# Attention trunk on one core: three of four transpose places of a head merged into one group

## The chip, the cores and the metric

The kernel runs on one core of one Trainium2 chip. The metric is the device time of one execution in microseconds (us). Before the change it is 638.24 us, the median of three runs (637.01 to 639.7).

## The reference

A trunk of two layers works on 512 tokens of 1024 features. The first layer mixes tokens by causal forgetting attention with 16 heads of 64 features, the second by a short gated convolution. Each mixer has a SiLU gate and an output projection, norms stand before and after, and behind each layer a gated per-layer embedding is added. The change lies in the attention:

```python
logits = einsum('bqhd,bkhd->bhqk', qi, k) * scale
logits = logits + ci[..., :, None] - c_keys[:, :, None, :]
logits = where(causal, logits, -inf)
probs = softmax(logits, axis=-1)
out = einsum('bhqk,bkhd->bqhd', probs, v)
```

The queries come in four blocks of 128, and all arithmetic is float32 to the reference's accuracy.

## The kernel before

Features lie on the partitions, tokens along the free axis. Float32 products are made of three matmuls on rounded operands (high by high, low by high, high by low): `products`, lines 1056 to 1058. For each operand ScalarE makes the rounded high part and VectorE or POOL (GpSimd) the remainder as the low part.

The program is written by hand, one instruction stream for each engine, tied by semaphores. Each engine executes its own stream in the written order, and so a wait holds up everything behind it on that engine. The attention part is a loop of nine turns, over pairs of heads (two heads of 64 features make one tile of 128). A turn projects q, k, v and z of one pair, and attends for the pair that the turn before projected. Turn 0 only projects, the last turn only attends, and there the output projection's first matmuls fill TensorE instead. The turns 2 to 7 are a hardware loop of three iterations of two turns.

A turn has 16 groups (`GROUPS`). In each, TensorE does six matmuls of the projection (128 x 512 outputs), four groups for one weight tile; in the last turn it is three. Around these the tables of lines 77 to 82 place the attention's steps, and all engines walk the same groups. The eight units u of a turn are the four query blocks of head 0 (u=0 to 3) and of head 1 (u=4 to 7). For a unit with i earlier blocks:

- `SCORE_AT`: TensorE's score matmuls (L1140, L1142), VectorE's logits with their bias (`score_logits`, L781), ScalarE's exponential (`score_exp`, L534). One group later VectorE normalises (`normalise`, L788 and L790), which signals `prob_ready`.
- `TRANSPOSE_AT`: TensorE transposes the i+1 key blocks of the probabilities (L1065) into a PSUM bank; ScalarE rounds them to the high part (`pt_round`, L544), VectorE takes the remainder (`pt_rest`, L796) and signals `tr_free` of that bank.
- `PV_AT`: TensorE multiplies with the values (L1172, L1173) once the remainder of the head's last unit is done. `SUM_AT`: ScalarE copies half of the result (`head_half`, L553), and VectorE adds the other (`head_sum`, L802) a group later.

There are three banks for transposes (`TR_BANKS`), taken in turn, so unit u=3 uses the bank of u=0 and u=7 that of u=4. The four `logit` buffers are free again when their transposes are done. In between stand the projection's own steps: VectorE scales the finished tiles out of PSUM (`scale`, L813, groups 4, 8, 12), ScalarE and VectorE split q (L574 in groups 4 and 5, L842 in groups 5 and 6) and k (L580 in group 8, L850 in groups 9 and 10), and in group 14 the values are transposed as well, into the same three banks. ScalarE casts a weight tile (`weight_hi`, L474) in groups 2, 6, 10 and 14, POOL makes its low part (L416) and adds the causal mask to the bias (L424). SP issues the DMAs that load weights and bias.

TensorE's step in a group, as it was:

```python
if attend and g in TRANSPOSE_AT:
    u = TRANSPOSE_AT[g]
    pe.wait_ge(prob_ready, count(u + 1 - 8, 8, m0, jj))
    wait(pe, tr_free[(USE_T + u) % TR_BANKS], tr_uses(USE_T + u, m0, jj))
    transposes(USE_T + u, ...)
```

Of the kernel before, what the change touches and what calls it, by code (L numbers as in the profile page):

```python
# [74 lines left out]
ACT_G = [2 * KT, 5 * KT]  # L75

SCORE_AT = {0: 0, 1: 1, 2: 2, 3: 3, 6: 4, 7: 5, 8: 6, 9: 7}
TRANSPOSE_AT = {3: 0, 4: 1, 5: 2, 6: 3, 9: 4, 10: 5, 11: 6, 12: 7}
PV_AT = {8: 0, 13: 1}
SUM_AT = {9: 0, 14: 1}  # L80
WEIGHTS_AT = 2
# [13 lines left out]
def wait(eng, sem, count):  # L95

    if not isinstance(count, int) or count > 0:
        eng.wait_ge(sem, count)
# [17 lines left out]
def trunk(nc, xT_in, pT_in, weights, f_in, b_f_in, pre_in, post_in, pe_in, taps_in, outT):  # L116
# [6 lines left out]
    with ctx:  # L123
# [165 lines left out]
        def count(c, per, m0, jj):  # L289
            return c + per * m0 + 2 * per * jj  # L290

        def halved(c, per, m0, jj):
            return (c + per * m0) // 2 + per * jj

        def tr_uses(c, m0, jj):

            return c // TR_BANKS + 9 // TR_BANKS * (m0 + 2 * jj)
# [16 lines left out]
        def causal(pt, i):  # L314

            part = pt[:, i * P:i * P + PT_STEP * (i + 1)]
            return part.rearrange("p (k c) -> p k c", c=PT_STEP)[:, :, 0:P]
# [149 lines left out]
        def _(act):  # L467
# [62 lines left out]
            def score_exp(u, m0, jj):  # L530

                act.wait_ge(logit_ready, count(u + 1 - 8, 8, m0, jj))
                b, n = u % LOGIT_BUFS, (u % TT + 1) * P
                nc.scalar.activation(logit[b][:, 0:n], logit[b][:, 0:n], ACT.Exp, scale=-1.0, bias=nmax[:, b:b + 1],  # L534
                                     accum_out=rsum[:, b:b + 1]).then_inc(exp_done, 1)

            def pt_round(u, m0, jj):
                n = USE_T + 9 * m0 + u
                act.wait_ge(tr_done, count(USE_T + u + 1, 9, m0, jj))
                if u % TT == 0:  # L540

                    wait(act, pv_done, count(u // TT - 2, 2, m0, jj))
                i = u % TT
                nc.scalar.copy(causal(pt_hi, i), ps_tr[n % TR_BANKS][:, 0:(i + 1) * P].rearrange("p (k c) -> p k c", c=P)  # L544
                               ).then_inc(pt_hi_done, 1)
# [9 lines left out]
            def turn(m0, jj, project, attend):  # L555
                m = m0 + 2 * jj
                b = m0 % 2
                s = STEP_QKVZ + 4 * m0
                for g in range(GROUPS):
                    if attend and g in TRANSPOSE_AT:  # L560
                        pt_round(TRANSPOSE_AT[g], m0, jj)
                    if attend and g in SCORE_AT:
                        score_exp(SCORE_AT[g], m0, jj)
                    if g == 1 and attend:

                        act.wait_ge(pj_free[(s - 1) % 2], halved(STEP_QKVZ - 1, 4, m0, jj) + 1)
                        nc.scalar.activation(z_tanh[:], scaled[1][:], ACT.Tanh, scale=0.5
                                             ).then_inc(z_tanh_done, 1)
                    if g in (4, 5) and project:

                        h = g - 4
                        act.wait_ge(pj_free[s % 2], halved(STEP_QKVZ, 4, m0, jj) + 1)
                        for r in range(2):
                            last = nc.scalar.copy(q_hi[b][h][r * DH:r * DH + DH, :], scaled[0][h * DH:h * DH + DH, :])  # L574
                        last.then_inc(q_hi_done, 1)
                    if g == 8 and project:
                        act.wait_ge(pj_free[(s + 1) % 2], halved(STEP_QKVZ + 1, 4, m0, jj) + 1)
                        for h in range(2):
                            own = slice(h * DH, h * DH + DH)
                            last = nc.scalar.copy(k_st[b][h][own, :], scaled[1][own, :])  # L580
                        last.then_inc(k_hi_done, 1)
                    if g == WEIGHTS_AT and not project:
                        weight_hi(SLOT_OUT[0] + 3, SLOT_OUT[0] + 3)
                    if g % 4 == WEIGHTS_AT and project and attend:

                        weight_hi(count(3 + g // 4, 4, m0, jj), 3 + 4 * m0 + g // 4)
                    if attend and g in SUM_AT:
                        head_half(SUM_AT[g], m0, jj)
                    if g == V_AT and project:
                        n = USE_V  # L590
                        act.wait_ge(tr_done, count(USE_V + 1, 9, m0, jj))

                        wait(act, pv_done, count(0, 2, m0, jj))

                        dst = v_st[:].rearrange("p t (a b c) -> p t a b c", a=2, c=DH)
                        src = ps_tr[n % TR_BANKS][:].rearrange("p (t h c) -> p t h c", h=2, c=DH)
                        for h in range(2):
                            last = nc.scalar.copy(dst[:, :, h, h, :], src[:, :, h, :])
                        last.then_inc(v_hi_done, 1)
                    if not attend:  # L600
                        for j in TURN_0_WEIGHTS.get(g, []):
                            weight_hi(3 + j, 3 + j)
                    if attend and g == GROUPS - 1:
                        act.wait_ge(u_ready, m)
                        nc.scalar.copy(act_hi[1][:, bass.ds(m - 1, 1), :], o_u[:].rearrange("p (o c) -> p o c", o=1)
                                       ).then_inc(act_hi_done, 1)
# [134 lines left out]
        def _(dve):  # L741
# [51 lines left out]
            def pt_rest(u, m0, jj):  # L793
                n, i = USE_T + 9 * m0 + u, u % TT
                dve.wait_ge(pt_hi_done, count(u + 1 - 8, 8, m0, jj))
                nc.vector.tensor_tensor(causal(pt_lo, i), ps_tr[n % TR_BANKS][:, 0:(i + 1) * P].rearrange("p (k c) -> p k c", c=P),  # L796
                                        causal(pt_hi, i), ALU.subtract).then_inc(tr_free[n % TR_BANKS], 1)
# [6 lines left out]
            def turn(m0, jj, project, attend):  # L804
# [11 lines left out]
                for g in range(GROUPS):  # L816
# [11 lines left out]
                        score_logits(SCORE_AT[g], m0, jj)  # L828
                    if attend and g - 1 in SCORE_AT:
                        normalise(SCORE_AT[g - 1], m0, jj)  # L830
                    if attend and g in TRANSPOSE_AT:
                        pt_rest(TRANSPOSE_AT[g], m0, jj)
                    if g == 2 and attend:

                        dve.wait_ge(z_tanh_done, m)
# [213 lines left out]
        def _(pe):  # L1049
# [62 lines left out]
            def turn(m0, jj, project, attend):  # L1112
                b = m0 % 2
                for g in range(GROUPS):
                    j = g // 4
                    s = STEP_QKVZ + 4 * m0 + j
                    if attend and g in TRANSPOSE_AT:
                        u = TRANSPOSE_AT[g]
                        pe.wait_ge(prob_ready, count(u + 1 - 8, 8, m0, jj))
                        wait(pe, tr_free[(USE_T + u) % TR_BANKS], tr_uses(USE_T + u, m0, jj))  # L1120
                        transposes(USE_T + u, [logit[u % LOGIT_BUFS][:, k * P:(k + 1) * P] for k in range(u % TT + 1)])
# [6 lines left out]
                    if attend and g in SCORE_AT:  # L1128
                        u = SCORE_AT[g]
# [196 lines left out]
```

## Time and profile before

| what | value |
|---|---|
| median of three runs | 638.24 us (637.01 to 639.7) |
| the profiled execution | 638.95 us, its span 637.2 us |
| TensorE matmul busy | 627.2 us, 98% of the span |
| VectorE busy | 387.6 us, 61% |
| ScalarE busy | 326.1 us, 51% |
| POOL busy | 300.6 us, 47% |
| transposes of probabilities | 160 instructions, 28.2 us busy |

The span is what the profiler sees of the program; the execution's own time lies 1.75 us above it. Matmuls overlap and their ends are modelled, so TensorE's busy share says little by itself: the start times of its instructions tell what each really took. A row of the timeline gives the start and the duration in us, the engine, the line, the operation, output and inputs, the shapes and how many instructions were merged, and in brackets the idle time of the engine just before it with what ended it. The last turn attends at about 248 to 267 us, the first that attends begins at about 39 us.

### The profile page before, as it was taken

The page shows a single profiled execution, that of the slowest core. Times are in us where ns is not written, and L with a number is a line of the kernel's source. Part 1 is how long each engine was busy: PE and PEld are TensorE (multiplying, and loading weights), DVE is VectorE, ACT ScalarE, POOL GpSimd, SP SyncE. Part 2 cuts the span into 40 slices and gives each one's busy share as a digit, 9 for nine tenths or more (in the row PEclk, how much of TensorE's full clock was granted, in tenths as well). Part 3 has the DMA queues.
Part 4 walks back from the last instruction along what each step waited for, and adds up shares of the span by engine and source line. Part 5 has one row for each costly group of instructions (what it writes and reads, how often), then busy time and mean ns, then how long its engine had stood idle before and what let it go on. Part 6 is the DMA issues. An engine that isn't in the chain of part 4 may idle for free.

```text
span 637.2 us, 9284 instructions
## 1 busy us (share of the span) xinstructions
PE 627.2 (98%) x2928; PEld 516.5 (81%) x2928; DVE 387.6 (61%) x779; ACT 326.1 (51%) x563; POOL 300.6 (47%) x404
## 2 busy tenths in 40 slices
PE   7999999999999999999999999999999999999997
PEld 4887888888888888888787888888888888887886
DVE  5648786787878697645968735342434343367864
ACT  7738566665656576565666633231222222466451
POOL 1876554636455465200357557546544742002470
PEclk9999999999999999999999999999999999999999
DMA  6363333333433333045103323323223331351031
GB/s 206 109 181 137 108 108 112 120 129 112 113 111 121 128 127 108 34 158 173 33 3 105 125 67 111 119 99 106 91 81 117 99 132 67 116 182 66 1 132 67
DMA packets 27161, 68.69 MB, mean 108 GB/s; under 512 B 3568, under 2 KB 10096, under 8 KB 27136
## 3 DMA queue, kind: packets, MB, share of 16 engines
q1 hardware_dynamic: 27136, 68.37, 33.3%
q8 instruction: 14, 0.23, 0.1%
q14 instruction: 11, 0.09, 0.0%
HBM read 66.23 MB, written 2.13 MB: 107 GB/s over the span
## 4 chain that ended last, share of the span: by engine, by line
PE 88%; DVE 3%; POOL 3%; issue 2%; ACT 2%; DMA 1%; SPq 0%; DVEq 0%; POOLq 0%
PE ps_pj L1056 25%; PE ps_pj L1058 24%; PE ps_pj L1057 24%; PE ps_tr L1065 3%; POOL w_lo L416 3%; PE ps_o L1173 2%; PE ps_o L1172 1%; PE ps_tr L1056 1%; PE ps_tr L1058 1%; PE ps_tr L1057 1%; PE ps_sc L1142 1%; PE ps_sc L1140 1%; DMA w_raw<-in_weights 1%; DVE pt_lo L796 1%; PE ps_o L1097 1%
## 5 line engine op out<-in xcount | busy, mean ns | idle before, releaser
L416 POOL TENSOR_TENSOR w_lo<-w_raw,w_hi 128x256 fp32r<-128x256 f32 x316 | 242.3, 800 | 131.6 <-ACT w_hi L474 131.4
L1056 PE MATMUL ps_pj<-act_hi,w_hi 128*128 128x512 f32 (+1 forms) x728 | 287.6, 395 | 0.8 <-issue 0.5
L1058 PE MATMUL ps_pj<-act_hi,w_lo 128*128 128x512 f32 (+1 forms) x728 | 282.5, 388 | 0.0
L1057 PE MATMUL ps_pj<-act_lo,w_hi 128*128 128x512 f32 (+1 forms) x728 | 282.2, 388 | 0.0
L1058 PEld LDWEIGHTS ps_pj<-act_hi,w_lo 128*128 128x128 f32 x728 | 136.7, 188 | 28.4
L1056 PEld LDWEIGHTS ps_pj<-act_hi,w_hi 128*128 128x128 f32 x728 | 136.9, 188 | 27.5 <-issue 2.7
L1057 PEld LDWEIGHTS ps_pj<-act_lo,w_hi 128*128 128x128 f32 x728 | 137.0, 188 | 24.6
L474 ACT CAST w_hi<-w_raw 128x1024 fp32r<-128x1024 f32 x96 | 100.5, 1048 | 91.1 <-DMA w_raw<-in_weights 68.6
L451 POOL TENSOR_TENSOR acc<-acc,sq 128x512 f32<-128x512 f32 x14 | 22.4, 1602 | 115.9 <-ACT sq L630 115.6
L424 POOL TENSOR_TENSOR bias<-bias,future 128x128 f32<-128x128 f32 x64 | 34.3, 567 | 69.8 <-DMA bias<-negc_scratch 69.8
L534 ACT ACTIVATE logit<-logit,nmax 128x128 f32<-128x128 f32 (+1 forms) x64 | 36.0, 563 | 44.6 <-DVE nmax L781 44.4
L913 DVE TENSOR_TENSOR w_lo<-w_raw,w_hi 128x1024 fp32r<-128x1024 f32 x17 | 20.8, 1225 | 25.1 <-ACT w_hi L474 25.1
L796 DVE TENSOR_TENSOR pt_lo<-ps_tr,pt_hi 128x128 fp32r<-128x128 f32 (+1 forms) x64 | 30.6, 481 | 8.1 <-ACT pt_hi L544 7.9
L790 DVE TENSOR_SCALAR logit<-logit,rrec 128x128 f32<-128x128 f32 (+1 forms) x64 | 33.3, 521 | 2.3
L781 DVE CUSTOM_DVE_ANT_0 logit<-ps_sc,bias 128x128 f32<-128x128 f32 (+1 forms) x64 | 31.1, 488 | 2.8 <-PE ps_tr L1065 1.3
L544 ACT CAST pt_hi<-ps_tr 128x128 fp32r<-128x128 f32 (+1 forms) x64 | 26.9, 424 | 6.6 <-PE ps_tr L1065 5.7
L1065 PE MATMUL ps_tr<-ident,logit 128*128 128x128 f32 x160 | 28.2, 274 | 1.1 <-DVE logit L790 1.1
L1033 DVE TENSOR_TENSOR cv_z<-ps_pj,rs 128x512 f32<-128x512 f32 x8 | 5.5, 691 | 38.1 <-PE ps_pj L1058 38.1
L1065 PEld LDWEIGHTS ps_tr<-ident,logit 128*128 128x128 f32 x160 | 20.6, 140 | 8.6 <-DVE logit L790 2.4
L1013 DVE TENSOR_TENSOR cv_w<-ps_pj,cv_c 128x512 f32<-128x512 f32 x8 | 5.5, 692 | 31.1 <-PE ps_pj L1058 31.1
L802 DVE TENSOR_TENSOR o_u<-ps_o,o_half 64x512 f32<-64x512 f32 x16 | 11.0, 688 | 21.9 <-ACT o_half L553 21.7
L842 DVE TENSOR_TENSOR q_lo<-scaled,q_hi 64x512 fp32r<-64x512 f32 x32 | 23.0, 718 | 1.9 <-ACT q_hi L574 1.5
(149 smaller groups left out, 748.3 us busy)
## 6 DMA issues: line engine op xcount, KB each, us to landing
w_raw<-in_weights SPq DMA_DIRECT2D x100, 512.0 KB, 3.4
bias<-negc_scratch SPq DMA_DIRECT2D x16, 256.0 KB, 7.4
bias<-negc_scratch SPq DMA_DIRECT2D x16, 192.0 KB, 6.2
xT<-in_xT SPq DMA_DIRECT2D x8, 256.0 KB, 4.0
bias<-negc_scratch SPq DMA_DIRECT2D x16, 128.0 KB, 4.9
out<-xT SPq DMA_DIRECT2D x7, 256.0 KB, 2.0
bias<-negc_scratch SPq DMA_DIRECT2D x16, 64.0 KB, 3.3
p_in<-in_pT SPq DMA_DIRECT2D x2, 512.0 KB, 4.6
```

The lines of the kernel that those rows point to most:

```text
L416: last = nc.gpsimd.tensor_tensor(w_lo[place % RING][:, tiles], w_raw[stream(place) % RAW][:, tiles], w_hi[place % RING][:, tiles], ALU.sub ...
L424: nc.gpsimd.tensor_tensor(diagonal, diagonal, future[:], ALU.add).then_inc(bias_ready[h], 1)
L474: nc.scalar.copy(w_hi[place % RING][:], w_raw[position % RAW][:]).then_inc(w_hi_done, 1)
L534: nc.scalar.activation(logit[b][:, 0:n], logit[b][:, 0:n], ACT.Exp, scale=-1.0, bias=nmax[:, b:b + 1], accum_out=rsum[:, b:b + 1]).then_in ...
L544: nc.scalar.copy(causal(pt_hi, i), ps_tr[n % TR_BANKS][:, 0:(i + 1) * P].rearrange("p (k c) -> p k c", c=P)).then_inc(pt_hi_done, 1)
L781: nc.vector.tensor_tensor_reduce(out=logit[b][:, 0:n], in0=ps_sc[u % 2][:, 0:n], in1=bias[h][:, i, 0:n], scale=-1.0, scalar=3e38, op0=ALU. ...
L790: nc.vector.tensor_scalar(logit[b][:, 0:n], logit[b][:, 0:n], rrec[:, b:b + 1], None, ALU.mult).then_inc(prob_ready, 1)
L796: nc.vector.tensor_tensor(causal(pt_lo, i), ps_tr[n % TR_BANKS][:, 0:(i + 1) * P].rearrange("p (k c) -> p k c", c=P), causal(pt_hi, i), AL ...
L1056: nc.tensor.matmul(out, w_h, a[0][:, k, tokens], start=k == first, stop=False)
L1057: nc.tensor.matmul(out, w_h, a[1][:, k, tokens], start=False, stop=False)
L1058: end = nc.tensor.matmul(out, w_l, a[0][:, k, tokens], start=False, stop=k == last)
L1065: last = nc.tensor.transpose(ps_tr[n % TR_BANKS][:, t * P:(t + 1) * P], tile, ident[:])
```

## The change

The table `TRANSPOSE_AT` names a list of units for a group instead of one. The units of head 0 were transposed in groups 3, 4, 5 and 6; now u=0, 1 and 2 stand in group 5 and u=3 stays in group 6. For head 1 groups 9, 10, 11 and 12 become group 11 (u=4, 5, 6) and group 12 (u=7). TensorE, ScalarE (`pt_round`) and VectorE (`pt_rest`) go through the list in order.

```diff
-TRANSPOSE_AT = {3: 0, 4: 1, 5: 2, 6: 3, 9: 4, 10: 5, 11: 6, 12: 7}
+TRANSPOSE_AT = {5: [0, 1, 2], 6: [3], 11: [4, 5, 6], 12: [7]}
...
-                    if attend and g in TRANSPOSE_AT:
-                        pt_round(TRANSPOSE_AT[g], m0, jj)
+                    if attend:
+                        for u in TRANSPOSE_AT.get(g, []):
+                            pt_round(u, m0, jj)
...
-                    if attend and g in TRANSPOSE_AT:
-                        pt_rest(TRANSPOSE_AT[g], m0, jj)
+                    if attend:
+                        for u in TRANSPOSE_AT.get(g, []):
+                            pt_rest(u, m0, jj)
...
-                    if attend and g in TRANSPOSE_AT:
-                        u = TRANSPOSE_AT[g]
+                    for u in TRANSPOSE_AT.get(g, []) if attend else []:
                         pe.wait_ge(prob_ready, count(u + 1 - 8, 8, m0, jj))
```

On VectorE, head 1 of the first turn that attends, groups 10 to 12, before (lines of the kernel before; `logit` is the normalising, `pt_lo` the remainder, `o_u` the sum of head 0):

```order
L790 TENSOR_SCALAR logit<-logit,rrec 128x384
L796 TENSOR_TENSOR pt_lo<-ps_tr,pt_hi 128x128
L850 TENSOR_TENSOR k_st<-scaled,k_st 64x512
L788 RECIPROCAL rrec<-rsum 128x1
L790 TENSOR_SCALAR logit<-logit,rrec 128x512
L796 TENSOR_TENSOR pt_lo<-ps_tr,pt_hi 128x2x128
L850 TENSOR_TENSOR k_st<-scaled,k_st 64x512
L802 TENSOR_TENSOR o_u<-ps_o,o_half 64x512
L796 TENSOR_TENSOR pt_lo<-ps_tr,pt_hi 128x3x128
```

and now, in the changed kernel's line numbers:

```order
L791 TENSOR_SCALAR logit<-logit,rrec 128x384
L852 TENSOR_TENSOR k_st<-scaled,k_st 64x512
L789 RECIPROCAL rrec<-rsum 128x1
L791 TENSOR_SCALAR logit<-logit,rrec 128x512
L852 TENSOR_TENSOR k_st<-scaled,k_st 64x512
L803 TENSOR_TENSOR o_u<-ps_o,o_half 64x512
L797 TENSOR_TENSOR pt_lo<-ps_tr,pt_hi 128x128
L797 TENSOR_TENSOR pt_lo<-ps_tr,pt_hi 128x2x128
L797 TENSOR_TENSOR pt_lo<-ps_tr,pt_hi 128x3x128
```

The remainders of u=4 and u=5 moved behind the second `k_st` subtraction and the sum of head 0.

On ScalarE, head 0 of the same turn, from the weight cast of group 2 on, before (`pt_hi` is the rounding, `logit` the exponential, `q_hi` the cast of q):

```order
L474 CAST w_hi<-w_raw 128x1024
L544 CAST pt_hi<-ps_tr 128x128
L534 ACTIVATE logit,rsum<-logit,nmax 128x512
L544 CAST pt_hi<-ps_tr 128x2x128
L574 CAST q_hi<-scaled 64x512 x2
L544 CAST pt_hi<-ps_tr 128x3x128
```

and now:

```order
L474 CAST w_hi<-w_raw 128x1024
L534 ACTIVATE logit,rsum<-logit,nmax 128x512
L575 CAST q_hi<-scaled 64x512 x2
L544 CAST pt_hi<-ps_tr 128x128
L544 CAST pt_hi<-ps_tr 128x2x128
L544 CAST pt_hi<-ps_tr 128x3x128
```

The roundings of u=0 and u=1 moved behind the exponential of u=3 and the first two casts of q.

## Rows read from the trace of the kernel before

**Rows 1.** The page, the chain of work that ended last, share by engine.
```profile
PE 88%; DVE 3%; POOL 3%; issue 2%; ACT 2%; DMA 1%; SPq 0%; DVEq 0%; POOLq 0%
```

**Rows 2.** Timeline of turn 1: start us, us, engine, line, operation, count, [idle <-releaser].
```profile
47.19 1.05 ACT L474 CAST w_hi<-w_raw 128x1024 fp32r<-128x1024 f32 x1 [3.26 <-DMA w_raw<-in_weights]
48.14 0.26 ACT L544 CAST pt_hi<-ps_tr 128x128 fp32r<-128x128 f32 x1
49.35 1.25 ACT L574 CAST q_hi<-scaled 64x512 fp32r<-64x512 f32 x2
50.08 0.66 PE L1065 MATMUL ps_tr<-ident,logit 128*128 128x128 f32 x4 [0.82 <-DVE logit L790]
62.09 0.60 PE L1065 MATMUL ps_tr<-ident,logit 128*128 128x128 f32 x4
62.30 0.90 DVE L850 TENSOR_TENSOR k_st<-scaled,k_st 64x512 fp32r<-64x512 f32 x1
65.63 0.50 PE L1172 MATMUL ps_o<-pt_hi,v_st 128*128 128x512 f32 x1 [0.18 <-DVE pt_lo L796]
```

**Rows 3.** Timeline of the last turn.
```profile
254.03 0.55 PE L1065 MATMUL ps_tr<-ident,logit 128*128 128x128 f32 x3 [0.24 <-DVE logit L790]
262.65 1.48 ACT L544 CAST pt_hi<-ps_tr 128x256 fp32r<-128x256 f32 x3
264.00 1.14 DVE L796 TENSOR_TENSOR pt_lo<-ps_tr,pt_hi 128x384 fp32r<-128x384 f32 x2
265.19 0.50 PE L1172 MATMUL ps_o<-pt_hi,v_st 128*128 128x512 f32 x1 [0.28 <-DVE pt_lo L796]
```

**Rows 4.** Timeline of TensorE in a steady turn, groups 9 to 12.
```profile
146.50 0.29 PE L1065 MATMUL ps_tr<-ident,logit 128*128 128x128 f32 x1
...
147.09 0.39 PE L1056 MATMUL ps_pj<-act_hi,w_hi 128*128 128x512 f32 x1
...
150.07 0.49 PE L1065 MATMUL ps_tr<-ident,logit 128*128 128x128 f32 x3
150.31 0.47 PE L1056 MATMUL ps_pj<-act_hi,w_hi 128*128 128x512 f32 x1
150.63 0.39 PE L1057 MATMUL ps_pj<-act_lo,w_hi 128*128 128x512 f32 x1
...
151.79 0.60 PE L1065 MATMUL ps_tr<-ident,logit 128*128 128x128 f32 x4
...
152.46 0.39 PE L1057 MATMUL ps_pj<-act_lo,w_hi 128*128 128x512 f32 x1
```

**Rows 5.** Timeline of the same turn, groups 4 and 6.
```profile
137.86 1.25 ACT L574 CAST q_hi<-scaled 64x512 fp32r<-64x512 f32 x2 [0.50 <-DVE scaled L813]
...
139.90 0.60 PE L1065 MATMUL ps_tr<-ident,logit 128*128 128x128 f32 x4
```

**Rows 6.** Timeline of VectorE in the same turn, groups 9 to 11.
```profile
147.45 0.69 DVE L781 CUSTOM_DVE_ANT_0 logit<-ps_sc,bias 128x512 f32<-128x512 f32 x1
...
148.26 0.42 DVE L790 TENSOR_SCALAR logit<-logit,rrec 128x384 f32<-128x384 f32 x1
...
148.91 0.68 DVE L850 TENSOR_TENSOR k_st<-scaled,k_st 64x512 fp32r<-64x512 f32 x1
...
150.41 0.41 DVE L796 TENSOR_TENSOR pt_lo<-ps_tr,pt_hi 128x256 fp32r<-128x256 f32 x1
150.85 0.92 DVE L850 TENSOR_TENSOR k_st<-scaled,k_st 64x512 fp32r<-64x512 f32 x1
151.80 0.68 DVE L802 TENSOR_TENSOR o_u<-ps_o,o_half 64x512 f32<-64x512 f32 x1
152.41 0.54 DVE L796 TENSOR_TENSOR pt_lo<-ps_tr,pt_hi 128x384 fp32r<-128x384 f32 x1
```

**Rows 7.** Timeline of ScalarE and POOL in the same turn.
```profile
148.50 0.72 ACT L534 ACTIVATE logit<-logit,nmax 128x512 f32<-128x512 f32 x1
...
149.74 2.36 POOL L424 TENSOR_TENSOR bias<-bias,future 128x128 f32<-128x128 f32 x4 [3.20 <-DMA bias<-negc_scratch]
```

## The prediction

> **What bounds the kernel now.** I read the page's chain of waits first, then the timeline of the attention stretch engine by engine, then the few places where TensorE is released by something. The chain lies 88% on TensorE and 3% on VectorE [rows 1]: a change pays if it takes time out of TensorE's own queue or out of one of its rare waits, and it costs if it makes a new wait there. Nothing that merely rearranges VectorE or ScalarE shows.
>
> In the steady turns TensorE has no wait at all. In all of the attention stretch the timeline marks idle time on it four times: in turn 1 before transposes u=3 (0.82 us) and before the value product of head 1 (0.18 us) [rows 2], and in the last turn before u=2 (0.24 us, on the same kind of release) and before the value product of head 1 (0.28 us) [rows 3]. So what matters is whether the merged transposes are cheaper in TensorE's queue, and whether what they wait for is still early enough.
>
> **The change part by part.** Eight separate places of transposes in a turn become four. The same 20 transposes, 8 roundings (ScalarE) and 8 remainders (VectorE) are issued; no DMA is added or removed, and SP's and POOL's queues keep their order. Eight turns attend, so 16 heads are touched.
>
> *The transposes on TensorE.* Between two places five matmuls take 150.63 to 151.79 = 1.16 us, 0.232 us each [rows 4]. A place costs what passes up to the second matmul behind it, less 0.23 us. For three transposes: 150.63 - 150.07 - 0.23 = 0.33 us. For four: 152.46 - 151.79 - 0.23 = 0.44 us. For one, with two score matmuls in the stretch: 147.09 - 146.50 - 0.46 = 0.13 us [rows 4]. That is 0.11 us for each transpose and about 0.01 us for a place, so the two of the second block cost some 0.22 us. Apart: 0.13 + 0.22 + 0.33 = 0.68 us; six in a row by the same slope 0.66 us. Gain 0.02 us a head, **-0.3 us** over 16. Bounds: 0, and 0.09 us for each of the 32 places that go (the matmul right behind three transposes is followed after 150.63 - 150.31 = 0.32 us, not 0.23 [rows 4]), that is -2.9 us. I take the value by the slope, since rows with one, three and four all lie on it.
>
> *Head 0 in a steady turn.* u=3 goes into the PSUM bank that u=0 used three groups ago before and one group ago now. The remainder of u=0 must be done by then. ScalarE rounds u=0 behind the two casts of q, which begin at 137.86 and take 1.25 us [rows 5]: 139.11, the rounding 0.26 [rows 2] to 139.37, the remainder 0.28 (extrapolated from 0.41 and 0.54 us for two and three blocks [rows 6]) with 0.05 between engines to 139.70, and 0.05 to TensorE (264.00 + 1.14 to 265.19 [rows 3]): 139.75. TensorE comes there at 139.90 - 0.02 [rows 5]. It holds by 0.1 us, by more since VectorE frees the scaling that the casts wait for sooner. Cost nothing; if it fails, 0.1 or 0.2 us a turn.
>
> *Head 1 in a steady turn.* Here u=7 needs the bank of u=4, and the remainder of u=4 now stands behind the second k_st subtraction and the head's sum on VectorE, which before stood behind it. From the row times [rows 6]: the scores of u=7 no longer follow a transpose, so the logits start 0.13 us sooner, at 147.32; normalising u=6 0.81 later, 148.13; the first k_st 148.48 (0.65 less the 0.28 remainder and a small gap, 0.35); the normalised u=7 done 1.50 later (148.91 to 150.41), 149.98, where the second k_st starts; the head's sum 0.95 later, 150.93; the remainder of u=4 0.61 later, 151.54, ending at 151.82; TensorE at 151.87. It arrives at 151.79 - 0.02 = 151.77 [rows 4]. The exponential of u=7 now starts about 148.2, takes 0.72 us [rows 7] and is done before 149.3, so it does not bind. So a **wait of 0.10 us**, and 0.06 us because the first weight load is then exposed (four transposes take 0.66 us after a wait [rows 2], 0.60 without [rows 4]): 0.17 us in each of six turns, **+1.0 us**. Below it is nothing, where k_st is not stretched: the second k_st takes 0.92 us under POOL's mask additions and the first 0.68 us beside none [rows 6, 7], and 0.24 us less ends the wait. Above it is 0.5 us a turn. Behind the waiting transposes stand the whole projection of groups 12 and 13 and the value product, so the wait passes to the end one for one.
>
> The Trainium skill's page "SBUF — State Buffer", section "Who interferes with whom", says that a VectorE instruction with two inputs in SBUF contends with a GpSimd instruction that reads SBUF, and that the later one is blocked until the first is done. By that rule a k_st that begins under the masks loses up to a whole mask addition, and the sum would come to 642.3 us; the row shows a loss of 0.24 us, and the sum below goes by the row.
>
> *Turn 1.* ScalarE is late: its weight cast ran from 47.19, after 3.26 us of waiting for a DMA [rows 2]. Before, the rounding of u=0 came right behind it at 48.14, and TensorE waited only for the probabilities of u=3 (50.08). Now behind it come the exponential of u=3 (48.14 + 0.72, as long as that of u=7 [rows 7]), both casts of q (1.25, to 50.11), and then the rounding of u=0 (0.26), 0.05, the remainder (0.28), 0.05: u=3 starts at 50.76, **0.68 us later**. At u=7 TensorE then comes at 62.09 + 0.68 = 62.77. On VectorE the second k_st, at 62.30 before, moves ahead by the two remainders (0.28 + 0.41 and gaps, say 0.75) to 61.55; 0.95 to the sum, 0.61 to the remainder of u=4, 0.28, 0.05: 63.44. The value product of head 1 follows after four transposes (0.44), twelve matmuls (2.78) and the exposed load (0.06): 66.7 instead of 65.63 [rows 2]. **+1.0 us**, the two waits and the one that they swallow together.
>
> *Last turn.* Groups hold three matmuls, not six. ScalarE was done with the half head at 262.65 [rows 3]; the head's sum 0.05 later takes 0.61, the remainder 0.28, 0.05: u=7 at 263.6. Then 0.44 + 0.06 + 6 x 0.23: the value product at 265.5 instead of 265.19. **+0.3 us**.
>
> *Moved too:* the weight cast of group 10 on ScalarE passes ahead of two roundings and comes some 0.6 us sooner. POOL, which subtracts behind it, is still in its masks then (149.74 + 2.36 [rows 7]), and the tile is needed only in the next turn. Nothing. The remainders of groups 3 and 4 leave VectorE where it then idles. Nothing.
>
> *Sum:* -0.3 + 0 + 1.0 + 1.0 + 0.3 = **+2.0 us** on the profiled execution's 638.95 us (span 637.2 us): 640.95 us. That execution lay 0.71 us above the median of the runs, 638.24 us; on the median's footing it is **640.2 us**, 0.3% more. A measurement here tells about 0.5% (3.2 us) from no change, so the forecast counts as no change.
>
> **The rivals.**
> - *No new wait in the steady turns.* The margin at u=7 is a tenth of a microsecond. If the second k_st, moved 0.9 us forward, begins before POOL's masks, it takes 0.68 us, and the remainder is done at 151.6. For it: the masks begin only at 149.74 [rows 7], 0.24 us ahead of the k_st. Against: that is still ahead. Time: 640.2 - 1.0 = 639.2 us; without turn 1's as well, should its weight tile come earlier, 638.2 us.
> - *Slower: u=7 becomes a real wait in every turn.* Place: group 12 on TensorE, released by the remainder of u=4. If the second k_st is held for a whole mask addition (2.36 / 4 = 0.59 us [rows 7] instead of the 0.24), the wait is 0.17 + 0.35 = 0.5 us in six turns: +2.1 us, 642.3 us, slower by 0.6%. It decides from a wait of 0.37 us a turn on, (3.2 - 1.0) / 6: there the total passes 0.5%. For it: the whole chain logits, normalise, k_st, normalise, k_st, sum has no slack left. Against: the row shows 0.24 us, not 0.59. This is also the Trainium skill's rule from the page named above, followed to its end.
> - *Each place costs its slow matmul.* If a merged run saves 0.09 us at each of the 32 places: 640.2 - 2.6 = 637.6 us. Against: the rows with one, three and four transposes, which share the slow matmul and still lie on a line through nearly nothing.
>
> **How the numbers follow.** The forecast as summed, with its waits of 0 to 0.35 us: 0.60. No new steady wait: 0.22. The real wait: 0.13. The slow matmul: 0.05. The likeliest is 640.2 us. The range reaches down to 637.6 (no waits and the cheaper places) and up to 642.3 (the real wait): the two ends leave out 2 in 10 with the spread of the runs, 637.01 to 639.7. Slower by over 0.5% (over 641.4 us) is the third case and the upper edge of the first: 0.16. Faster by over 0.5% (under 635.1 us) follows from none of the cases, and is left with 0.02. The rest, 0.82, is no change.
>
> **What would show it.** Right: six transposes in a row, their place costing 0.66 us; u=3 of turn 1 near 50.8 us with a wait of some 1.5 us, released by a remainder instead of a normalisation; in the steady turns small waits of TensorE, 0.1 to 0.2 us, at the four transposes of group 12, released by the remainder line; last value product 0.3 us behind the shift that it inherits. Wrong: no idle on TensorE at group 12 (then the first rival); waits there of 0.4 us or more (the second); a six-run under 0.6 us (the third); a wait at group 6 in the steady turns, which I count as covered.

## The result and the profile after

The changed kernel takes 643.43 us, the median of six runs (642.71 to 644.99), beside 637.81 us for the kernel before on the same chip (six runs, 636.69 to 639.7). The ratio is 1.0083 with a 95% interval of 1.0066 to 1.0099: slower by 0.8%, some 5.6 us. The forecast was 640.2 us and its range ended at 642.3 us, so both missed.

The start times of TensorE's first score matmul in each turn give a table by stage (us). "Again" is a second profile of the same kernel.

| stage | before | before again | after | after again |
|---|---|---|---|---|
| start of turn 1 | 38.87 | 40.20 | 39.91 | 39.76 |
| turn 1 | 31.31 | 30.64 | 31.30 | 33.81 |
| turns 2 to 7 | 178.38 | 178.32 | 180.98 | 180.43 |
| last turn, up to the value product of head 1 | 16.63 | 16.42 | 17.44 | 17.60 |
| span of the execution | 637.2 | 637.6 | 641.7 | 643.6 |

The steady turns are the repeatable part: 29.72 us each before (only turn 2 takes up to 29.77), 30.06 to 30.23 after, 29.88 to 30.31 in the second profile. In the first pair that is 2.60 us over six turns, 0.43 us a turn, in the second 2.11 us, 0.35 a turn; the prediction had 0.17. The start and turn 1 vary between executions, over all profiles by 3.5 and 3.9 us. Part of that is TensorE's clock: its granted share was 0.92 from 0 to 10 us and 0.91 from 10 to 20 us in the first profile after, 0.83 from 10 to 20 us in the second before, and 1.00 there in the other two, all of it before the attention begins. So of the 5.6 us of the timed runs the profiles account for 2.1 to 2.7 in the steady turns and 0.8 to 1.2 in the last turn.

The chain of waits after the change, against [rows 1], and the view of waits on TensorE from 36 to 270 us (what waited, on what: us in total, times, longest):

```profile
PE 82%; DVE 6%; issue 4%; POOL 3%; ACT 2%; DMA 1%; SPq 0%; DVEq 0%; POOLq 0%; ACTq 0%
```

```profile
PE ps_tr L1067 <- DVE pt_lo L797: 2.9, 8, 1.0
PE ps_tr L1067 <- DVE logit L791: 0.5, 1, 0.5
```

TensorE lost six points of the chain and VectorE gained three. A new releaser has appeared: the remainder line, eight times in the attention stretch, ahead of transposes: once at u=3 (turn 1), seven times at u=7. In turn 6 the view marks no wait, but there too u=7 starts 22.39 us into the turn, before 22.11.

TensorE's timeline in turn 4 after the change, groups 11 and 12, against [rows 4]:

```profile
151.71 0.82 PE L1067 MATMUL ps_tr<-ident,logit 128*128 128x128 f32 x6
152.28 0.47 PE L1058 MATMUL ps_pj<-act_hi,w_hi 128*128 128x512 f32 x1
152.60 0.39 PE L1059 MATMUL ps_pj<-act_lo,w_hi 128*128 128x512 f32 x1
...
153.52 0.40 PE L1060 MATMUL ps_pj<-act_hi,w_lo 128*128 128x512 f32 x1
154.16 0.63 PE L1067 MATMUL ps_tr<-ident,logit 128*128 128x128 f32 x4 [0.25 <-DVE pt_lo L797]
```

Six transposes cost 152.60 - 151.71 - 0.23 = 0.66 us by the prediction's own rule. The last projection matmul starts at 153.52 and the next instruction could start 0.23 us later, at 153.75; u=7 starts at 154.16, **0.41 us late**. The bracket shows only 0.25 us, since it counts from the modelled end of the matmul (0.40 us long) and not from the 0.23 us at which matmuls follow each other.

VectorE and POOL in the same turn, against [rows 6] and [rows 7]:

```profile
149.32 0.69 DVE L782 CUSTOM_DVE_ANT_0 logit<-ps_sc,bias 128x512 f32<-128x512 f32 x1
...
150.13 0.55 DVE L791 TENSOR_SCALAR logit<-logit,rrec 128x384 f32<-128x384 f32 x1
150.71 0.84 DVE L852 TENSOR_TENSOR k_st<-scaled,k_st 64x512 fp32r<-64x512 f32 x1
...
151.75 0.49 DVE L791 TENSOR_SCALAR logit<-logit,rrec 128x512 f32<-128x512 f32 x1
152.27 0.83 DVE L852 TENSOR_TENSOR k_st<-scaled,k_st 64x512 fp32r<-64x512 f32 x1
153.13 0.68 DVE L803 TENSOR_TENSOR o_u<-ps_o,o_half 64x512 f32<-64x512 f32 x1
153.74 0.27 DVE L797 TENSOR_TENSOR pt_lo<-ps_tr,pt_hi 128x128 fp32r<-128x128 f32 x1
```

```profile
150.00 2.55 POOL L424 TENSOR_TENSOR bias<-bias,future 128x128 f32<-128x128 f32 x4 [1.40 <-DMA bias<-negc_scratch]
```

This is the order that the prediction followed step by step, with some things other than forecast. POOL's masks begin 0.68 us after the logits of u=7 instead of 2.29 us after them (149.74 against 147.45 [rows 6, 7]), and so they run from before the first k_st to 0.28 us into the second (150.00 + 2.55 against 152.27). **Both** k_st subtractions are longer for it, 0.84 and 0.83 us, where the first was counted at 0.68. The normalising of u=6, which now lies beside them too, takes 0.55 us instead of 0.42. And from the end of the remainder of u=4 (153.74 + 0.27) to the start of the transposes pass 0.15 us, not 0.05.

Turn 1, against [rows 2]:

```profile
47.61 1.05 ACT L474 CAST w_hi<-w_raw 128x1024 fp32r<-128x1024 f32 x1 [2.64 <-DMA w_raw<-in_weights]
48.57 0.72 ACT L534 ACTIVATE logit<-logit,nmax 128x512 f32<-128x512 f32 x1
49.29 1.23 ACT L575 CAST q_hi<-scaled 64x512 fp32r<-64x512 f32 x2
50.55 0.92 ACT L544 CAST pt_hi<-ps_tr 128x128 fp32r<-128x128 f32 x3
```

```profile
51.28 0.63 PE L1067 MATMUL ps_tr<-ident,logit 128*128 128x128 f32 x4 [1.03 <-DVE pt_lo L797]
```

From the start of the late weight cast to u=3 it is 51.28 - 47.61 = 3.67 us, before 50.08 - 47.19 = 2.89 us [rows 2]: 0.78 us more, forecast 0.68.

The last turn, against [rows 3]:

```profile
257.22 0.64 DVE L791 TENSOR_SCALAR logit<-logit,rrec 128x384 f32<-128x384 f32 x1
```

```profile
257.92 0.55 PE L1067 MATMUL ps_tr<-ident,logit 128*128 128x128 f32 x3 [0.52 <-DVE logit L791]
267.61 0.63 PE L1067 MATMUL ps_tr<-ident,logit 128*128 128x128 f32 x4 [0.52 <-DVE pt_lo L797]
269.63 0.50 PE L1173 MATMUL ps_o<-pt_hi,v_st 128*128 128x512 f32 x1
```

There u=7 waits as forecast, and u=2 waits 0.52 us for its normalising where it waited 0.24 before [rows 3]. In the second profile u=2 waits 0.26 us and u=3, for the remainder of u=0, 0.33 us.

### The profile page after: what moved, and what is told of

Its sections match the earlier page's. It is cut to its first block, busy times and chain, and to the rows that moved or that the text cites. A ratio compares the mean times of both kernels' runs of the same rounds, so it can differ in the third digit from the quotient of the medians.

```text
span 641.7 us, 9287 instructions
## 1 busy us (share of the span) xinstructions
PE 629.5 (98%) x2928; PEld 516.9 (81%) x2928; DVE 391.7 (61%) x779; ACT 325.6 (51%) x563; POOL 304.1 (47%) x404
## 4 chain that ended last, share of the span: by engine, by line
PE 82%; DVE 6%; issue 4%; POOL 3%; ACT 2%; DMA 1%; SPq 0%; DVEq 0%; POOLq 0%; ACTq 0%
PE ps_pj L1058 23%; PE ps_pj L1060 23%; PE ps_pj L1059 23%; POOL w_lo L416 2%; PE ps_tr L1067 2%; PE ps_tr L1058 1%; PE ps_tr L1060 1%; PE ps_tr L1059 1%; DVE k_st L852 1%; PE ps_o L1174 1%; PE ps_o L1173 1%; PE ps_sc L1143 1%; PE ps_sc L1141 1%; DVE q_lo L844 1%; DVE o_u L803 1%
## 5 line engine op out<-in xcount | busy, mean ns | idle before, releaser
L424 POOL TENSOR_TENSOR bias<-bias,future 128x128 f32<-128x128 f32 x64 | 36.1, 594 | 56.5 <-DMA bias<-negc_scratch 56.5
L797 DVE TENSOR_TENSOR pt_lo<-ps_tr,pt_hi 128x128 fp32r<-128x128 f32 (+1 forms) x64 | 29.2, 483 | 5.0 <-ACT pt_hi L544 4.6
L544 ACT CAST pt_hi<-ps_tr 128x128 fp32r<-128x128 f32 (+1 forms) x64 | 24.3, 432 | 9.8 <-PE ps_tr L1067 9.1
L1067 PEld LDWEIGHTS ps_tr<-ident,logit 128*128 128x128 f32 x160 | 18.5, 140 | 10.9 <-issue 4.7
L1067 PE MATMUL ps_tr<-ident,logit 128*128 128x128 f32 x160 | 23.2, 275 | 3.5 <-DVE pt_lo L797 2.9
```

Source lines behind the costliest of these rows:

```text
L424: nc.gpsimd.tensor_tensor(diagonal, diagonal, future[:], ALU.add).then_inc(bias_ready[h], 1)
L1067: last = nc.tensor.transpose(ps_tr[n % TR_BANKS][:, t * P:(t + 1) * P], tile, ident[:])
```

## The experiments

Two theories of the steady loss were put against each other. Theory W: it is TensorE's wait at u=7, for the remainder of u=4 behind k_st and the head's sum. Theory P: a merged run of transposes itself costs TensorE time. "Steady turn" below is the time between the first scores of turns 2 to 7.

**Only head 0 merged.**

```diff
-TRANSPOSE_AT = {5: [0, 1, 2], 6: [3], 11: [4, 5, 6], 12: [7]}
+TRANSPOSE_AT = {5: [0, 1, 2], 6: [3], 9: [4], 10: [5], 11: [6], 12: [7]}
```

> Only head 0's first three units stand together (group 5); head 1 keeps groups 9, 10, 11, 12. Theory W (the loss is TensorE's wait at u=7 for the PSUM bank of u=4, whose remainder stands behind the second k_st and the head's sum): no idle at group 12 in the steady turns, turn period back to 29.7 us (before 29.72, changed kernel about 30.15), time 637.5 to 639.0 us, at most turn 1's wait at u=3. Theory P (merged runs cost TensorE time of their own, head by head): about half of the loss, 640.6 us.

638.74 us, ratio to before 1.0022 (1.0005 to 1.004). A steady turn takes 29.73 us, only turn 6 29.85: head 0 costs nothing in five of six. In turn 1 it brings the later u=3:

```profile
46.39 1.05 ACT L474 CAST w_hi<-w_raw 128x1024 fp32r<-128x1024 f32 x1 [2.57 <-DMA w_raw<-in_weights]
```

```profile
50.05 0.63 PE L1067 MATMUL ps_tr<-ident,logit 128*128 128x128 f32 x4 [0.96 <-DVE pt_lo L797]
```

3.66 us from the cast to u=3, the same as in the changed kernel.

**Only head 1 merged.**

```diff
-TRANSPOSE_AT = {5: [0, 1, 2], 6: [3], 11: [4, 5, 6], 12: [7]}
+TRANSPOSE_AT = {3: [0], 4: [1], 5: [2], 6: [3], 11: [4, 5, 6], 12: [7]}
```

> Only head 1's first three units stand together (group 11); head 0 keeps groups 3, 4, 5, 6. Theory W: six steady turns lose some 0.43 us each and the last 0.5 us, turn 1 is as before at u=3: 640.5 to 641.5 us. Theory P: about half of the loss, 640.6 us, but with idle time at no particular place and a longer run of six on TensorE in head 1.

643.88 us, ratio 1.0109 (1.0093 to 1.0125), steady turns 30.09 to 30.27 us, 181.07 us together. The whole steady loss is head 1's. The total lies over what was expected; all four runs had a mean granted clock of 0.995 to 0.997, while only two of the eighteen of the kernel before beside them were under 0.998.

**The order alone.** TensorE transposes in eight places as before; ScalarE and VectorE keep the merged order.

```diff
+PE_TRANSPOSE_AT = {3: [0], 4: [1], 5: [2], 6: [3], 9: [4], 10: [5], 11: [6], 12: [7]}
...
-                    for u in TRANSPOSE_AT.get(g, []) if attend else []:
+                    for u in PE_TRANSPOSE_AT.get(g, []) if attend else []:
```

> TensorE transposes where it did before (eight places); only ScalarE's roundings and VectorE's remainders follow the merged order. Theory W: the wait at u=7 is there all the same, since the remainder of u=4 stands where it stands in the changed kernel: 641.5 to 643.5 us. Theory P: 637.8 us, as before, since TensorE has no merged run.

643.52 us, ratio 1.0099 (1.0082 to 1.0116), steady turns 30.18 to 30.32 us. Nothing is merged on TensorE here, and the loss in the steady turns is the same; theory P falls. TensorE in turn 4 and its waits in the attention stretch:

```profile
150.03 0.49 PE L1068 MATMUL ps_tr<-ident,logit 128*128 128x128 f32 x3
...
152.08 0.63 PE L1068 MATMUL ps_tr<-ident,logit 128*128 128x128 f32 x4 [0.17 <-DVE pt_lo L798]
```

```profile
PE ps_tr L1068 <- DVE pt_lo L798: 2.4, 8, 0.6
PE ps_tr L1068 <- DVE logit L792: 0.5, 1, 0.5
```

The same release at the same place, here at u=7 in all eight turns that attend.

**The sum behind the remainders.** VectorE adds the halves of head 0 at the end of group 11, so that nothing but k_st stands ahead of the remainder of u=4.

```diff
+HEAD_SUM_AT = {11: 0, 15: 1}
...
-                    if attend and g - 1 in SUM_AT:
-                        head_sum(SUM_AT[g - 1], m0, jj)
+                    if attend and g in HEAD_SUM_AT:
+                        head_sum(HEAD_SUM_AT[g], m0, jj)
```

> The changed kernel, with VectorE's sum of head 0 moved from group 10 to group 11, behind the three remainders. The remainder of u=4 comes 0.61 us sooner. Theory W: the wait of about 0.45 us a turn at u=7 is gone, 2.6 us in the steady turns and some of the last: 640.0 to 641.0 us, period 29.7 us. Theory P: 643.4 us, unchanged.

639.45 us, ratio 1.0037 (1.0021 to 1.0052). The total is a little under what was expected. Steady turns 30.07, 29.94, 29.69, 29.71, 29.71 and 29.80 us. In the first two it is head 0 that waits: u=3 starts 10.43 and 10.35 us into the turn instead of 10.18, each time 0.15 us behind the end of the remainder of u=0. VectorE and TensorE in turn 4:

```profile
150.99 1.19 DVE L798 TENSOR_TENSOR pt_lo<-ps_tr,pt_hi 128x128 fp32r<-128x128 f32 x3
152.10 0.67 DVE L804 TENSOR_TENSOR o_u<-ps_o,o_half 64x512 f32<-64x512 f32 x1
```

```profile
151.73 0.60 PE L1068 MATMUL ps_tr<-ident,logit 128*128 128x128 f32 x4
```

The wait is gone while both k_st still lie beside the masks (0.84 and 0.83 us). It is the 0.61 us of the sum, taken from in front of the release, that does it. **The same with head 1 alone merged:**

> Head 0 as before the change, head 1 merged, and VectorE's sum of head 0 behind the remainders. Theory W: nothing of the loss is left in the steady turns (period 29.7 us) and none at u=3 of turn 1; at most 0.3 us in turns 1 and the last: 637.6 to 638.4 us. Theory P (a merged run of head 1 costs TensorE time of its own): 640 us or more.

639.83 us, ratio 1.002 (1.0006 to 1.0034), steady turns 29.74 to 29.79 us: again cured. The total lies over the expected 637.6 to 638.4 us; in turn 1 of its profile u=3 waits 0.88 and u=7 0.51 us, and the last turn takes 17.03 us.

**The masks out of the way.** POOL's masks of head 0 move behind the next weight remainder, and nothing on VectorE moves.

```diff
-                mask(m, 0)
                 weight_lo(5 + 4 * m, 5)
+                mask(m, 0)
```

> The changed kernel, with POOL's mask additions for head 0's next bias moved behind one weight remainder, so that they no longer run beside VectorE's two k_st subtractions. Theory M (of the wait of about 0.45 us a turn, the stretching of the normalising and the two k_st under POOL makes some 0.35 us, 0.83 against 0.69 us each and 0.55 against 0.42 us): the k_st take 0.69 us, the turn period falls from 30.15 to 29.85 us or less, time 641.2 to 642.2 us. Theory O (the order on VectorE alone makes the wait, POOL is no part of it): 643.4 us, unchanged.

642.73 us, ratio 1.0062 (1.0042 to 1.0081): the total missed what was expected, the steady turns did not, 29.72 to 29.78 us. VectorE, TensorE and POOL in turn 4:

```profile
149.82 0.69 DVE L852 TENSOR_TENSOR k_st<-scaled,k_st 64x512 fp32r<-64x512 f32 x1
...
151.24 0.69 DVE L852 TENSOR_TENSOR k_st<-scaled,k_st 64x512 fp32r<-64x512 f32 x1
...
152.57 1.06 DVE L797 TENSOR_TENSOR pt_lo<-ps_tr,pt_hi 128x128 fp32r<-128x128 f32 x3
```

```profile
152.99 0.63 PE L1067 MATMUL ps_tr<-ident,logit 128*128 128x128 f32 x4
```

```profile
154.75 1.72 POOL L424 TENSOR_TENSOR bias<-bias,future 128x128 f32<-128x128 f32 x4
```

Both k_st take 0.69 us, the four masks 1.72 us, and the wait is gone. What the total lost is turn 1, 32.78 us long, for a reason of the edit's own: there the first masks stood behind a weight remainder that came late, and TensorE waited 1.66 us for the logits. So the edit was made again for m of 1 and more only, for the changed kernel, for it with the later sum, and for the kernel before as a control:

```diff
+            def turn(m, later=True):
...
+                if not later:
+                    mask(m, 0)
                 weight_lo(5 + 4 * m, 5)
+                if later:
+                    mask(m, 0)
...
-            with pool.Fori(0, PAIRS) as m:
+            turn(0, False)
+            with pool.Fori(1, PAIRS) as m:
```

> The changed kernel, the mask for head 0 behind one weight remainder on POOL in all turns but the first, so that turn 1 keeps its order. Theory M (POOL beside the k_st makes the steady wait): steady period 29.75 us as in the run that moved every mask, turn 1 back to 30.6 to 31.3 us from 32.78, and so 2.5 us under the changed kernel: 640.0 to 641.5 us. Theory O (POOL is no part of it): as the changed kernel, 643.4 us.

> Both cures on the changed kernel, the sum of head 0 behind the remainders and the mask later. If both take away the same wait, no more than one of them: steady 29.72 us, last turn 16.8 us, 638.5 to 640.0 us. If each took away something of its own: under 637.5 us, faster than the kernel before.

> The kernel before with the mask later in the same way. It has no wait in the steady turns, so the k_st get shorter and nothing else: same as before within 0.2%, 637.5 to 639.0 us. A gain of 2 us or more would mean that the mask's place pays by itself, and that the runs with it say nothing on the change.

> The changed kernel once more on the chip of the three above, to compare with: 0.8 to 0.9% slower than before, steady period 30.15 us, the wait at group 12 in every turn.

All four ran on one chip beside 638.04 us for the kernel before (24 runs). The changed kernel again: 643.75 us, 1.0089 (1.0071 to 1.0108); in its turn 2 next to nothing is lost (29.88 us), so the wait does not stand in every turn as expected. With the masks later: 640.39 us, 1.0035 (1.0023 to 1.0047), steady turns 29.72 to 29.78 us; 3.4 us of the loss is gone. Some of the 3.4 goes with the clock: three of the six runs of the changed kernel had a mean granted clock under 0.998, and one of these eight; the medians of the others are 643.02 and 640.36 us. The steady turns of the profiles give 2.0 to 2.5 us of it. With both edits: 639.73 us, 1.0031 (1.0017 to 1.0044), steady turns 29.70 to 29.71 us. In the steady turns two cures together give no more than one, so they take away the same wait. The control: 638.69 us, 1.0011 (1.0002 to 1.002), steady turns 29.72 us. In the kernel before the masks' place is worth nothing, although there too both k_st go down to 0.69 us; the shorter k_st pays only where a release hangs on it.

**The kernel before, profiled again**, for how far turn 1 varies:

> The kernel before, profiled once more. If the first profiled execution of it (638.95 us, 1.1 us above the median of the repeated runs) lost time in turn 1 by a late weight tile, this one shows turn 1 some 0.5 us shorter than 31.31 us and the steady turns at 29.72 us again; if not, the same 31.3 us.

639.38 us in a single execution, span 637.6 us; its stages stand in the table above. Over all profiles turn 1 takes 29.93 to 33.81 us. In the longest, the changed kernel profiled again, the late cast started at 48.56 us, 0.95 later than in the first, after waiting for its weight tile, and TensorE waited 2.12 us for u=3:

```profile
52.22 1.03 PE L1067 MATMUL ps_tr<-ident,logit 128*128 128x128 f32 x4 [2.12 <-DVE pt_lo L797]
```

The cast-to-u=3 time was 3.66 us once more. Behind that wait TensorE's clock fell: the granted share is 1.00 from 50 to 52 us, 0.50 from 53 to 55 us (1.2 instead of 2.4 GHz) and 1.00 again from 56 us on. The four transposes took 1.03 us instead of 0.63, and from u=3 to the next turn passed 21.35 us, 19.93 in the first profile. So a longer wait at u=3 was here followed by a second loss, 1.4 us, larger than the 0.78 us by which the change delays u=3.

**Why the masks come sooner.** In turn 4 they begin 18.34 us into the turn, before 20.06. The weight cast of group 10 begins 0.59 us sooner in the turn (19.95 against 20.54), which the prediction saw and counted at nothing. POOL's remainder follows it, a weight load of SP waits for that, and the bias loads stand behind that load. The test moves the cast behind the roundings:

```diff
-                    if g % 4 == WEIGHTS_AT and project and attend:
+                    if (g in (2, 6, 14) or g == 11) and project and attend:
```

> The changed kernel, but ScalarE's weight cast of group 10 stands behind the roundings of group 11; nothing is left out. In the changed kernel that cast begins 19.95 us into turn 4, 0.59 us sooner than in the kernel before (20.54), and POOL's masks begin 18.34 us into the turn instead of 20.06. Theory (the earlier cast lets POOL's remainder, the weight load that waits for it and so the bias loads behind that load in SP's queue come sooner): with the cast later than before, near 21.2 us into the turn, the masks of turns 3 to 7 begin at 19.8 us or later, the first k_st takes 0.69 us, TensorE's wait at u=7 falls from 0.41 us to 0.2 us or less, a steady turn takes 29.7 to 29.9 us, and the whole 639 to 641.5 us. Rival (the masks' time is set elsewhere, as by how the bias loads share the DMA engines): the masks stay at 18.2 to 18.9 us into the turn, a steady turn takes 30.1 to 30.2 us, and the whole 643 to 644 us. A third way: POOL's later remainder becomes late for TensorE itself, which would show as waits for w_lo at the head of a projection.

642.78 us, ratio 1.0083 (1.0054 to 1.0112): no cure, and that theory does not stand as put. The cast came 21.3 to 21.6 us into a steady turn, later than before the change, yet the masks came 18.2 to 19.9 us into it. But the run separates the two cases inside one execution. Turn 3 and turn 4:

```profile
119.06 0.69 DVE L852 TENSOR_TENSOR k_st<-scaled,k_st 64x512 fp32r<-64x512 f32 x1
...
120.48 0.83 DVE L852 TENSOR_TENSOR k_st<-scaled,k_st 64x512 fp32r<-64x512 f32 x1
...
149.26 0.81 DVE L852 TENSOR_TENSOR k_st<-scaled,k_st 64x512 fp32r<-64x512 f32 x1
```

```profile
120.03 2.46 POOL L424 TENSOR_TENSOR bias<-bias,future 128x128 f32<-128x128 f32 x4 [2.93 <-DMA bias<-negc_scratch]
...
148.99 2.42 POOL L424 TENSOR_TENSOR bias<-bias,future 128x128 f32<-128x128 f32 x4 [1.42 <-DMA bias<-negc_scratch]
```

```profile
122.37 0.63 PE L1067 MATMUL ps_tr<-ident,logit 128*128 128x128 f32 x4
...
153.01 0.63 PE L1067 MATMUL ps_tr<-ident,logit 128*128 128x128 f32 x4 [0.46 <-DVE pt_lo L797]
```

In turns 2 and 3 the masks begin only when the first k_st is done or nearly, it takes 0.69 us, and the turn takes 29.90 us: 0.18 us over 29.72, as much as the prediction forecast (0.17). In turn 4 they begin before it, and the wait is long again; so it is in turn 6 (30.37 us), where the first k_st takes 0.69 us but the normalising of u=7 0.67 instead of 0.49.

## Why the prediction was right and where it failed

**The place and the mechanism were right.** The loss is a wait of TensorE at u=7, released by the remainder of u=4, passed on one for one: the order alone brings it, head 1 alone brings it, and taking 0.61 us of the sum or the masks from in front of the release removes it.

**The failed step is "Head 1 in a steady turn", +1.0 us; it measured 2.6, and 2.1 in the second profile.** The wait was forecast at 0.10 us and measured 0.41. The chain of that step, from the start of the logits of u=7, in us; beside the changed kernel's turn 4 stand two turns of the runs above, one in which the masks begin behind the first k_st (turn 3 of the run with the cast later) and one in which they stand behind the weight remainder (turn 4 of the run with the masks later):

| from the step before to | forecast | changed, turn 4 | masks behind the first k_st | masks away |
|---|---|---|---|---|
| normalising of u=6 | 0.81 | 0.81 | 0.81 | 0.81 |
| first k_st | 0.35 | 0.58 | 0.45 | 0.45 |
| second k_st | 1.50 | 1.56 | 1.42 | 1.42 |
| head's sum | 0.95 | 0.86 | 0.86 | 0.72 |
| remainder of u=4 | 0.61 | 0.61 | 0.61 | 0.61 |
| its end | 0.28 | 0.27 | 0.27 | 0.27 |
| transposes of u=7 can start | 0.05 | 0.15 | 0.15 | 0.15 |
| together | 4.55 | 4.84 | 4.57 | 4.43 |
| TensorE is there after | 4.45 | 4.43 | 4.43 | 4.43 |
| wait | 0.10 | 0.41 | 0.14 | 0.00 |

With no mask beside it the chain ends just when TensorE comes: the margin is nothing, and the 0.41 us are the 0.13, 0.14 and 0.14 us by which the masks lengthened the normalising of u=6 and the two k_st.

The step went wrong in three terms. *The spacing*, 0.20 us: the prediction let a k_st follow a normalising as closely as a remainder had. In the trace before, the remainder of u=5 starts at 150.41 [rows 6], before the normalising ahead of it ends (149.80 + 0.68):

```profile
149.80 0.68 DVE L790 TENSOR_SCALAR logit<-logit,rrec 128x512 f32<-128x512 f32 x1
```

A k_st starts 0.03 us behind that end; it could not start 0.35 us behind the start of a normalising that takes 0.42. *The release*, 0.10 us: it was taken from the row of a value product [rows 3]; into transposes it took 0.15. *The masks*: their time was carried over from the turn before the change, so that the first k_st was priced "beside none"; they came 1.7 us sooner in the turn. The forecast had as much lengthening in other places, 0.24 us at the second k_st and, without saying so, 0.19 in the normalising of u=7 (0.68 in the row above, 0.49 where nothing holds it). So it lies near the 0.14 us of the third column by luck.

Turn 4 took 30.18 - 29.72 = 0.46 us more: the 0.41, and 0.07 for the exposed weight load (7.68 instead of 7.61 us from u=7 to the next turn), less what the merging saved. The range counted such a wait only as the 0.5 us rival, with a chance of 0.13; that rival had the size and the sign right, but its price for one k_st, 0.59 us, was too large: no k_st lost more than 0.29 us in any profile.

**Moved too: "nothing" was not shown.** The steps that move the masks were looked at one by one, not along the cycle of cast, POOL's remainder, SP's loads and masks. With head 0 alone merged the masks begin 19.0 to 20.4 us into turns 2 to 7, as before the change (19.0 to 20.4), with head 1 alone 18.2 to 18.5: so it is head 1's part of the change that moves them. What in it does so stays open: in turn 4 the bias loads were issued 0.87 us sooner in the turn (142.06 - 131.66 = 10.40 against 140.95 - 129.68 = 11.27) and landed in 7.94 instead of 8.79 us, and moving the cast back did not undo that.

**The rule that was weighed.** The Trainium skill's page "SBUF — State Buffer", section "Who interferes with whom", has the later of the two blocked until the first is done. The traces agree, once the four masks are taken one by one. In turn 4 of the changed kernel:

```profile
150.00 0.46 POOL L424 TENSOR_TENSOR bias<-bias,future 128x128 f32<-128x128 f32 x1 [1.40 <-DMA bias<-negc_scratch]
150.41 0.58 POOL L424 TENSOR_TENSOR bias<-bias,future 128x128 f32<-128x128 f32 x1
150.95 0.91 POOL L424 TENSOR_TENSOR bias<-bias,future 128x128 f32<-128x128 f32 x1
151.83 0.73 POOL L424 TENSOR_TENSOR bias<-bias,future 128x128 f32<-128x128 f32 x1
```

An addition alone takes 0.46 us. The first k_st starts at 150.71, when the running addition has 0.29 us left, and takes 0.15 us more than 0.69; the third addition starts at 150.95, when that k_st has 0.59 us left, and takes 0.45 us more than 0.46. So the one that comes second loses what is left of the first, less 0.14 us. That holds to 0.01 us for every k_st that meets a mask in turns 1 to 7 of all profiles. The 0.24 us that the prediction read off [rows 6, 7] are the 0.37 us that were left of an addition, less 0.14, and a k_st that starts while no addition runs takes 0.69 us even if one starts right behind it (second profile after, turn 2: k_st from 92.49, addition from 92.52, which takes 0.98 us). The rival that followed this rule to its end went wrong in the price alone: 2.36 / 4 = 0.59 us holds what the additions themselves had lost, and what counts is only the rest of the one that is running.

**The transposes.** Their price of 0.66 us for six was right. Of the gain of 0.3 us at most some third is seen: with both cures a steady turn takes 29.69 to 29.71 us, 0.01 to 0.03 less than before, 178.23 against 178.32 us over the six. The third rival, a slow matmul saved at each place, falls with it.

**Head 0.** In the steady turns the margin at group 6 mostly held, as forecast: u=3 starts 10.18 us into the turn, 0.49 us behind the remainder of u=0, where 0.15 would do. In turn 2 of the first profile it did not hold: u=3 starts at 10.32, 0.15 us behind that remainder. Such turns stand in other runs too (two with the sum later, one with head 0 alone merged), 0.12 to 0.25 us each, which is the "0.1 or 0.2 us a turn" that the prediction named for this case. In turn 1 u=3 came 0.78 us later behind the cast against 0.68, the release of 0.15 instead of 0.05 us once more. The total of turn 1 can't be settled by the profiles: the first pair gives -0.01 us, the second +3.17, under a spread of 3.9 us.

**The last turn** was forecast at +0.3 us and measured 0.8 to 1.2. Of that 0.45 us lie between the two value products, where u=7 waits (7.19 us in both profiles after, 6.74 and 6.75 before); this is the forecast 0.3, a little too small. The rest, 0.36 and 0.72 us, lies ahead of them, in head 0, and was missed. In the first profile it is u=2: its normalising starts at 257.22 while a mask addition runs (257.19 to 257.65), and takes 0.64 us where this size took 0.42 [rows 6]. In the second u=2 comes as early as before, and u=3 waits 0.33 us for the remainder of u=0. The kernel before with later masks is longer there as well, 17.51 us against 16.42, all of it ahead of the first value product, which fits the time of the masks as a part of the cause; no run moved the masks of the last turn alone.

**What is left over.** The two first profiles differ by 4.5 us of span and the timed runs by 5.6; among the runs with a mean granted clock of 0.998 or more, on the chip with 24 runs of the kernel before, by 5.0 (643.02 against 638.01). The profiles place 3.3 to 3.4 us of it, in the steady turns and the last. Some 1.6 us are left for the start and turn 1. With only head 0 merged the timed runs are 0.95 us longer, of which the steady turns have 0.2 and the last turn 0.1 to 0.3, which leaves room for turn 1's later u=3, forecast at 0.68; the rest no run here places.

No version beats the kernel before. The nearest with merged places, 0.2 to 0.3% slower, are those without the wait in the steady turns.

## What to carry to other kernels

Moving a consumer later shortens the time in which its buffer must come free, so price the release by all that now stands ahead of it on the releasing engine. Where that sum leaves a margin of a tenth of a microsecond, vary every term that another engine can stretch, and don't take that engine's time from the trace before: here POOL's masks moved by 1.7 us in the turn, and the wait came to 0.41 us instead of 0.14. A start-to-start time holds only for the two instructions it was read from: a remainder could start before the normalising ahead of it ended, a k_st could not. A saved switch between kinds of matmul was worth 0.01 us a place, a lost margin 0.4 us a turn.

## What the runs showed of the hardware

- From the end of a VectorE remainder to the start of the transposes that wait for it pass 0.15 us (153.74 + 0.27 to 154.16; 0.14 to 0.15 at every such wait), and 0.05 us to a value product [rows 3].
- An idle time marked before a matmul understates the wait: 0.25 us in brackets, 0.41 us by the distance at which these matmuls follow each other.
- VectorE and POOL block each other by whole instructions. A k_st that starts while a mask addition runs loses what is left of it less 0.14 us (0.29 left, 0.15 lost; 0.37 left, 0.24 lost, both to 0.01 us), an addition that starts while a k_st or a normalising runs likewise (0.59 left, 0.45 lost; 0.42 left, 0.28 lost).
- Who starts first decides: k_st took 0.69 us when it began 0.03 us ahead of an addition, and that addition took 0.98 us instead of 0.46. Additions that began beside the logits, the remainders or the head's sum, which read PSUM, kept 0.46 us (at most 0.48).
- After a wait of 2.12 us TensorE's granted clock was at half (0.50 between 53 and 55 us), and from there to the end of the turn passed 1.4 us more than in the profile without such a fall (one profile).
